# Layer 1 of a streaming encoder: halves swapped by a permutation product, query tiles projected inside the attention loop, output units begun in the drain

**Trace summary.** How to read it: one execution, slowest core, us unless ns; L and a number is a source line. 1 busy time by engine, 2 the same in 40 slices (tenths; PEclk the granted TensorE clock), 3 DMA queues, 4 the chain that set the end, 5 groups by cost and what they waited for, 6 DMA issues and landing times.

```text
span 782.2 us, 14461 instructions; the slowest of 8 cores (775.1 to 782.2 us)
## 1 busy us (share of the span) xinstructions
PE 695.9 (89%) x4687; PEld 652.0 (83%) x4687; DVE 477.8 (61%) x974; ACT 366.0 (47%) x782; POOL 131.8 (17%) x153
## 2 busy tenths in 40 slices
PE   3899999667689999989999999999849899999995
PEld 3788879555578899989999999998827799999995
DVE  3782115776772768778877777885596415434444
ACT  5755118545663646343454444355866434222222
POOL 1357107681100010100000000000345300000000
PEclk9999999978989999999999999999958999999999
DMA  8832233204201555334445443447720078878800
GB/s 268 224 109 82 79 95 117 80 24 122 55 1 57 161 145 159 110 106 136 136 160 151 132 130 125 138 136 279 245 101 3 1 219 261 263 266 269 276 12 36
DMA packets 29209, 106.95 MB, mean 137 GB/s; under 512 B 3616, under 2 KB 4080, under 8 KB 28624
## 3 DMA queue, kind: packets, MB, share of 16 engines
q1 hardware_dynamic: 27296, 99.18, 39.9%
q0 software_dynamic: 1840, 6.85, 3.2%
HBM read 101.66 MB, written 2.52 MB: 133 GB/s over the span
## 4 chain that ended last, share of the span: by engine, by line
PE 59%; DVE 17%; issue 10%; ACT 6%; DMA 4%; POOL 2%; DVEq 1%; SPq 0%; ACTq 0%; POOLq 0%
PE PS L1339 24%; PE PS L1360 13%; PE PS L1417 6%; PE PS L1631 6%; DVE wlo L917 5%; DVE conv L920 4%; DMA whi<-whi 2%; PE PS L1527 2%; PE PS L1713 2%; DMA wraw<-w 2%; ACT whi L587 2%; PE PS L1577 1%; DVE v1T L917 1%; PE PS L1497 1%; PE PS L1512 1%
## 5 line engine op out<-in xcount | busy, mean ns | idle before, releaser
L917 DVE TENSOR_TENSOR wlo<-wraw,whi 128x1024 fp32r<-128x1024 f32 x90 | 111.2, 1247 | 43.7 <-ACT whi L587 43.7
L1339 PE MATMUL PS<-xhi,whi 128*128 128x322 f32 x368 | 116.1, 316 | 0.0
L1339 PE MATMUL PS<-xhi,wlo 128*128 128x322 f32 x368 | 114.5, 311 | 0.0
L1339 PE MATMUL PS<-xlo,whi 128*128 128x322 f32 x368 | 114.3, 311 | 0.0
L587 ACT CAST whi<-wraw 128x1024 fp32r<-128x1024 f32 x92 | 94.0, 1043 | 25.5 <-PEq L1422 10.7
L1360 PE MATMUL PS<-x,wbig 128*128 128x146 f32 x704 | 91.4, 287 | 0.0
L1360 PEld LDWEIGHTS PS<-x,wbig 128*128 128x128 f32 x704 | 89.2, 190 | 0.0
L1339 PEld LDWEIGHTS PS<-xlo,whi 128*128 128x128 f32 x368 | 69.9, 190 | 0.3
L1339 PEld LDWEIGHTS PS<-xhi,wlo 128*128 128x128 f32 x368 | 69.7, 189 | 0.0
L1339 PEld LDWEIGHTS PS<-xhi,whi 128*128 128x128 f32 x368 | 69.3, 188 | 0.3
L1339 PE MATMUL PS<-hhi,whi 128*128 128x320 f32 x176 | 57.1, 324 | 13.6 <-DVE resid L917 13.2
(11 more groups left out here) (230 smaller groups left out, 1504.5 us busy)
## 6 DMA issues: line engine op xcount, KB each, us to landing
wraw<-w SPq DMA_DIRECT2D x92, 512.0 KB, 3.9
wbig<-w SPq DMA_DIRECT2D x82, 512.0 KB, 4.8
xraw<-xt SPq DMA_DIRECT2D x3, 1024.0 KB, 15.9
whi<-whi SPq DMA_DIRECT2D x6, 256.0 KB, 4.6
resid<-xf POOLq DMA_DIRECT2D x1, 1288.0 KB, 11.5
xraw<-xt SPq DMA_DIRECT2D x2, 512.0 KB, 6.5
out_v<-values POOLq DMA_DIRECT2D x1, 768.0 KB, 8.5
invc<-invc POOLq DMA_DIRECT2D x1, 644.0 KB, 5.3
```

Source lines behind the costliest of these rows:

```text
L917: return nc.vector.tensor_tensor(dst, a, b, op)
L1339: last = nc.tensor.matmul(dst, w, x, start=start and i == 0, stop=stop and i == 2, skip_group_check=check)
```

**Timings so far.**

| what | value |
|---|---|
| time, median of three runs | 785.72 us |
| the profiled execution | 783.85 us |
| its span on the slowest core | 782.2 us |
| TensorE busy | 695.9 us (89%) |
| VectorE busy | 477.8 us (61%) |
| ScalarE busy | 366.0 us (47%) |
| GpSimd busy | 131.8 us (17%) |
| query units on TensorE | 547.2 to 563.7 us |
| first scores of the loop | 570.3 us |
| first output unit | 623.15 us |

**Computes.**

```python
def rope(x, pos):
    ...
    x1, x2 = xf[..., :d // 2], xf[..., d // 2:]
    return jnp.concatenate([x1 * cos - x2 * sin, x2 * cos + x1 * sin], axis=-1).astype(x.dtype)

def odd_mixer(h, pos, k_cache, v_cache, w_in, b_in, w_out, sink):
    z = h @ w_in + b_in
    q, k, v = jnp.split(z, [C_HEADS * C_DH, C_HEADS * C_DH + C_KV * C_DH], axis=-1)
    q = rope(q.reshape(B, S, C_KV, C_GROUP, C_DH), pos)
    k = rope(k.reshape(B, S, C_KV, C_DH), pos)
    ...
    o = swa_prompt(q, k, v, sink)      # softmax over scores and one sink per head, times v
    ...
    return o @ w_out, k_all[:, -C_CACHE:], v_all[:, -C_CACHE:]
```

**Patch.** The swapped halves of keys and queries now come from a product with a permutation matrix built at the start, and VectorE multiplies them by the sines straight from PSUM, with a swapped bias added. Three query units run ahead of the loop; the others are placed in its steps 0, 2, 4, 6 and 8, each with its rotation. Keys are parted by ScalarE and VectorE from the rotated tile itself, one key head at a time, and the four transfers go; GpSimd lays the plain copies of the queries beside the masks, which VectorE did. The first six of eight blocks of the first four output units are multiplied in the last steps of the loop, the other two after it. ScalarE loads its table for Sqrt before the norm ahead of the mixer. One PSUM bank instead of two takes the product with the values. The cut diff leaves out memory layout, the host's swapped bias and the rotation of layer 0.

```diff
+O1_EARLY = 6
...
         RK1 = len(ROPES)
-        ROPES += [dict(unit=UK1, src=k1z[:, :], n=N0, cos=cosf[:, :], sin=sinf[:, :], dst=K1[:, :], bias=P_BIN + 8)]
-        RQ1 = len(ROPES)
-        ROPES += [dict(unit=UQ1 + t, src=usum[:, 0, t % 2, :], n=N1, cos=cosq1[:, :], sin=sinq1[:, :],
-                       dst=q2T[:, t, :], bias=P_BIN + t) for t in range(KT)]
 
...
                 sp.dma_start(wbig[:, slot], io["w"][n]).then_inc(S(f"f_in{i % NB}"), 16)
-                if i == NB - 1:
-
-                    sp.wait_ge(S("r_add"), RK1 + 1)
-                    for g in range(C_KV):
-                        for half in (0, 64):
-                            sp.dma_start(kd[half:half + 64, g, 0:N0], K1[64 * g:64 * g + 64, :]).then_inc(S("kd"), 16)
...
+            for c in range(4):
+                last = nc.gpsimd.tensor_copy(swap[:, 32 * c:32 * c + 32], ident[:, 32 * (c ^ 1):32 * (c ^ 1) + 32])
+            last.then_inc(S("swap"), 1)
...
-            pool.dma_start(kd[:, :, N0:KEYS1], io["kc1"]).then_inc(S("kc1_in"), 16)
+            pool.dma_start(kd[:, :, :], io["kc1"]).then_inc(S("kc1_in"), 16)
             pool.dma_start(vc1[:, :], io["vc1"]).then_inc(S("kc1_in"), 16)
             for dst, src in ((cosf, io["cos"][:, F0:KV]), (sinf, io["sin"][:, F0:KV]), (cosq1, io["cosq1"]), (sinq1, io["sinq1"])):
                 pool.dma_start(dst[:, :], src).then_inc(S("tab1_in"), 16)
             query_masks()
-            rope(RK1)
-            for t in range(KT):
-                rope(RQ1 + t)
-            pool.wait_ge(S("r_add"), RK1 + 1)
+            def query_rope(t):
+
+                pool.wait_ge(S("q_sin"), t + 1)
+                tt(q2T[:, t, :], rt[:, t % 2, 0:N1], zs[:, t % 2, 0:N1], ALU.add).then_inc(S("q_rope"), 1)
+                pool.wait_ge(S("q_rope"), t + 1)
+                for odd in range(2):
+                    nc.gpsimd.tensor_copy(q2m[HALVES[odd], t, odd], q2T[HALVES[odd], t]).then_inc(S("q2_beside"), 1)
+                    pool.wait_ge(S("q2_beside"), 2 * t + odd + 1)
+
+            pool.wait_ge(S("k1_add"), 1)
             pool.dma_start(out["k1"], K1[:, :]).then_inc(S("st"), 16)
+            query_rope(0)
+            query_rope(1)
             pool.wait_ge(S("v1_ev"), 2)
             pool.dma_start(out["v1"], v1[:, 1:3, :]).then_inc(S("st"), 16)
             for q, (t, i) in enumerate(O_STEPS):
+                if q == 0:
+                    query_rope(2)
+                if q % 2 and (q + 5) // 2 < KT:
+                    query_rope((q + 5) // 2)
...
+            nc.scalar.activation(so_c[0:1, 0:1], epsT[0:1, 0:1], ACT.Sqrt)
...
-            act.wait_ge(S("w_used"), UV1 + 1)
+            act.wait_ge(S("w_used"), UK1)
             for odd in range(2):
                 rows = HALVES[1 - odd]
                 nc.scalar.copy(k1lo[rows, odd], maskA1[rows].unsqueeze(1).to_broadcast([64, C_KV, KEYS1])).then_inc(S("k1_mask"), 1)
-            rope(RK1)
-
-            def key1_hi():
-
-                act.wait_ge(S("kc1_in"), 32)
-                act.wait_ge(S("kd"), 64)
-                nc.scalar.copy(k1hi[:, :, :], kd[:, :, :]).then_inc(S("kd_hi"), 1)
+            act.wait_ge(S("kc1_in"), 32)
+            nc.scalar.copy(k1hi[:, :, N0:KEYS1], kd[:, :, :]).then_inc(S("kd_hi"), 1)
+
+            def key1_hi(g):
+
+                act.wait_ge(S("k1_add"), 1)
+                for odd in range(2):
+                    last = nc.scalar.copy(k1hi[HALVES[odd], g, 0:N0], K1[HALVES[g], :])
+                last.then_inc(S("k1_hi"), 1)
 
             def query_hi(t):
 
-                act.wait_ge(S("r_add"), RQ1 + t + 1)
+                act.wait_ge(S("q_rope"), t + 1)
+                if t == 0:
+                    act.wait_ge(S("w_used"), UV1 + 1)
                 for odd in range(2):
                     last = nc.scalar.copy(q2[HALVES[odd], t, odd], q2T[HALVES[odd], t])
                 last.then_inc(S("q2_hi"), 1)
 
-
+            key1_hi(0)
             act.wait_ge(S("kv1_r"), 2)
             identity(v1T[:, :], v1T[:, :], bias=col(P_BIN + 9)).then_inc(S("v1_t"), 1)
-            for t in range(KT):
-                rope(RQ1 + t)
-                if t >= 2:
-                    query_hi(t - 2)
-                if t == 3:
-                    key1_hi()
+            query_hi(0)
+            query_hi(1)
+            key1_hi(1)
...
-                    nc.scalar.copy(y2[:, t, NQ1 * tile:NQ1 * tile + NQ1], PS[:, 6 + i % 2, 0:NQ1]).then_inc(S("o_hi"), 1)
+                    nc.scalar.copy(y2[:, t, NQ1 * tile:NQ1 * tile + NQ1], PS[:, 6, 0:NQ1]).then_inc(S("o_hi"), 1)
...
-                if q < 2:
-                    query_hi(KT - 2 + q)
+                if q % 2 and (q + 3) // 2 < KT:
+                    query_hi((q + 3) // 2)
...
             def query1_lo(t):
 
-                if t in (1, 3):
-                    dve.wait_ge(S("kd_hi"), 1)
-                    rows = HALVES[t // 2]
-                    tt(k1lo[rows, t // 2], kd[rows], k1hi[rows].bitcast(F32), ALU.subtract).then_inc(S("kd_lo"), 1)
                 dve.wait_ge(S("q2_hi"), t + 1)
                 for odd in range(2):
                     a, b = HALVES[odd], HALVES[1 - odd]
                     tt(q2[b, t, odd], q2T[a, t], q2[a, t, odd].bitcast(F32), ALU.subtract).then_inc(S("q2_lo"), 1)
 
-                    nc.vector.tensor_copy(q2m[a, t, odd], q2T[a, t]).then_inc(S("q2_beside"), 1)
+            def query1_cos(t):
+
+                dve.wait_ge(S("w_used"), UQ1 + t + 1)
+                if t >= 2:
+                    dve.wait_ge(S("q_perm"), t - 1)
+                    dve.wait_ge(S("q_rope"), t - 1)
+                tt(usum[:, 0, t % 2, :], PS[:, 6 if t == 1 else 7, 0:N1], rB[:, bass.ds(own[0], N1)], ALU.mult).then_inc(S("q_sum"), 1)
+                dve.wait_ge(S("q_sum"), t + 1)
+                stt(rt[:, t % 2, 0:N1], usum[:, 0, t % 2, :], col(P_BIN + t), cosq1[:, :], ALU.add, ALU.mult)
+
+            def query1_sin(t):
+
+                dve.wait_ge(S("q_perm"), t + 1)
+                stt(zs[:, t % 2, 0:N1], PS[:, 6 if t == 1 else 7, QSW:QSW + N1], col(P_BSW + t), sinq1[:, :], ALU.add, ALU.mult) \
+                    .then_inc(S("q_sin"), 1)
+
+            def key1_lo(g):
+
+                dve.wait_ge(S("k1_hi"), g + 1)
+                for odd in range(2):
+                    last = tt(k1lo[HALVES[odd], odd, g, 0:N0], K1[HALVES[g], :], k1hi[HALVES[g], g, 0:N0].bitcast(F32), ALU.subtract)
+                last.then_inc(S("kd_lo"), 1)
 
             own.append(nc.s_assert_within(dve.value_load(shift[0:1, 0:1]), SHIFTS[0], SHIFTS[-1], skip_runtime_bounds_check_because="the host lays out one of SHIFTS"))
             norm_inverse(1)
 
-            for bank, dst in ((0, k1z), (1, v1T)):
-                dve.wait_ge(S("w_used"), UK1 + bank + 1)
-                tt(dst[:, :], PS[:, bank, 0:N0], rB[:, 0:N0], ALU.mult).then_inc(S("kv1_r"), 1)
-            rope(RK1)
-            for t in range(KT):
-                dve.wait_ge(S("w_used"), UQ1 + t + 1)
-                if t >= 2:
-                    dve.wait_ge(S("r_sw"), RQ1 + t - 1)
-                    dve.wait_ge(S("r_cos"), RQ1 + t - 1)
-
-                tt(usum[:, 0, t % 2, :], PS[:, 2 + t % 4, 0:N1], rB[:, bass.ds(own[0], N1)], ALU.mult).then_inc(S("q_sum"), 1)
-                if t >= 3:
-                    query1_lo(t - 3)
-                rope(RQ1 + t)
-                if t == 5:
-                    dve.wait_ge(S("v1_tr"), 1)
-                    nc.vector.tensor_copy(v1[:, 1:3, :], PS[:, 1, P:3 * P].rearrange("p (b c) -> p b c", b=2)).then_inc(S("v1_ev"), 1)
-                    nc.vector.tensor_copy(v1[0:V1_BLOCKS[0][1], 0, :], PS[0:V1_BLOCKS[0][1], 1, 0:P]).then_inc(S("v1_ev"), 1)
+            dve.wait_ge(S("w_used"), UK1 + 1)
+            tt(k1z[:, :], PS[:, 0, 0:N0], rB[:, 0:N0], ALU.mult).then_inc(S("kv1_r"), 1)
+            dve.wait_ge(S("tab1_in"), 64)
+            dve.wait_ge(S("kv1_r"), 1)
+            stt(rt[:, 0, 0:N0], k1z[:, :], col(P_BIN + 8), cosf[:, :], ALU.add, ALU.mult)
+            dve.wait_ge(S("k1_perm"), 1)
+            stt(zs[:, 0, 0:N0], PS[:, 2, 0:N0], col(P_BSW + 8), sinf[:, :], ALU.add, ALU.mult).then_inc(S("k1_sin"), 1)
+            dve.wait_ge(S("k1_sin"), 1)
+            tt(K1[:, :], rt[:, 0, 0:N0], zs[:, 0, 0:N0], ALU.add).then_inc(S("k1_add"), 1)
+            dve.wait_ge(S("kd_hi"), 1)
+            for odd in range(2):
+                rows = HALVES[odd]
+                last = tt(k1lo[rows, odd, :, N0:KEYS1], kd[rows], k1hi[rows, :, N0:KEYS1].bitcast(F32), ALU.subtract)
+            last.then_inc(S("kd_lo"), 1)
+            dve.wait_ge(S("k1_add"), 1)
+            dve.wait_ge(S("w_used"), UV1 + 1)
+            tt(v1T[:, :], PS[:, 1, 0:N0], rB[:, 0:N0], ALU.mult).then_inc(S("kv1_r"), 1)
+            key1_lo(0)
+            query1_cos(0)
+            query1_cos(1)
+            query1_sin(0)
+            dve.wait_ge(S("v1_tr"), 1)
```

(139 more changed lines are left out.)

**Estimate beforehand.** Once the loop runs, TensorE itself was taken as the limit. The terms 14.6 + 4 + 1.5 - 2.5 - 5.5 - 5 - 2 gave 5.1 us, with table and transfers 6.5 us off 785.7: 779 us, range 770 to 788.

**Outcome.** Change in run time: +0.81%.

The changed kernel takes 791.66 us (median; 784.34 before in the same runs). The ratio is 1.0081 with a 95% interval of 1.0044 to 1.0119: slower by 0.8%. Both medians count one execution that came out much longer than the rest (846.42 before, 818.4 after), as now and then happens with either kernel; the ratio leaves these out. The profiled execution took 788.79 us, its slowest core, core 4, 787.2 us.

A forecast was written before the change was run, and what follows sets the result against it.

The forecast's parts named there:

- Low clock: 4 us won back where TensorE had been waiting, 2 us left: Ahead of the loop, half clock stretched TensorE's work by about 4 us, counted as regained; 2 us of low clock stay.
- The strongest way to the other side: Short gaps ahead of the loop drop the clock; four query units (+8 us), first scores (+4 us); near 791, no chance given.
- First scores some 12 us earlier, with 5.5 us of new waits ahead of them: Ahead of the loop: first scores at about 558 us, while VectorE works through keys, values and two tiles in order.
- 14.6 us of idle time gone, 5.5 and 5 us of new waits: TensorE's 14.6 us idle between 563.0 and 586.5 us goes; new waits: 5.5 us ahead of first scores, 5 left for VectorE.
- The five query units moved fill gaps in the first six steps: In the loop: five units, 10 us, fill gaps only in the first six steps; the last two lengthen the loop.
- 1.5 us from output units begun in the drain: In the drain: output units begun there give about 1.5 us; the rest of that work only moves.
- 2.5 us for the swap products: On TensorE: nine small products replace ScalarE's swap copies and cost about 2.5 us, the keys' wider one counted double.
- The gain that was taken for the table and the transfers: Sqrt table loaded ahead and the keys' transfers gone: raise the sum from 5.1 us to 6.5 us.

**Why the prediction was wrong.**

The prediction was a gain of 6.5 us, to 779 us with a range of 770 to 788; measured were 791.66 us, 0.8% slower.

**The main cause of the outcome: the granted clock of TensorE fell to half, the 1.2 GHz level, while TensorE had work to do in the loop and in the drain.** Before the change it was at half for 23.9 us (core 7), in which TensorE was busy for 12.7, and full from there to the ConvFFN; after the change it was at half for 30.6 us, and TensorE was busy for 28.9 of them. With nothing but idle products put into the gaps of the changed kernel, the clock stayed at 1.00 on seven cores and fell once, for 3.4 us, on the eighth, and the time came to 783.93 us, ratio 1.0001 to the kernel before instead of 1.0081: the whole loss went, with every wait of the changed kernel kept. The mixer of layer 1, from the first query unit to the ConvFFN, took 93.3 us before the change (core 7), 100.3 after it and 93.1 with the gaps filled.

Point by point:

- *Low clock: 4 us won back where TensorE had been waiting, 2 us left.* This is the term that failed: in place of a net gain of 2 us, work at half clock more than doubled (12.7 to 28.9 us, above). On the slowest core the first two pairs of steps ran at 0.62 and 0.66 and took 9.1 and 10.1 us; filled, at 1.00, they took 7.1 and 7.5, so low clock cost 4.6 us there alone. The drain ran at 0.84 and 0.67, for which the sum had no term. What such a drain costs shows with all eight query units ahead of the loop and two PSUM banks for the product with the values: its 149 products took 16.4 us at 1.00 on one core and 20.9 at 0.76 on another, in one execution.
- *The strongest way to the other side: short gaps ahead of the loop drop the clock, four query units and the first scores run at half speed, 791 us.* That this number agrees with the measured one is luck. Ahead of the loop and in the first scores the clock was 1.00; in the loop two query units ran at half (4.23 us each on the slowest core instead of 2.23), and more than half of the work at low clock stood in the later steps and in the drain, which nothing in the forecast names.
- *First scores some 12 us earlier, with 5.5 us of new waits ahead of them.* They came 10.7 us after the first query unit instead of 23.1, so 12.4 us earlier. This step held, and the waits were shorter than forecast: 3.2 us on the slowest core (6.70 us less 3.47 busy).
- *14.6 us of idle time gone, 5.5 and 5 us of new waits.* The sum of these came out: over the mixer TensorE's idle time fell by 4.0 us (core 7, 18.2 to 14.2), where they come to 4.1. It came out by luck, as the waits ahead of the scores were shorter, and inside the loop no idle time went: 9.3 us before, 9.5 after.
- *One PSUM bank for the product with the values.* The sum left it out. Put alone into the kernel before, it took that kernel from 785.23 to 790.80 us (ratio 1.0109). It adds seven waits of 2.1 us in all; after five of them, of 0.24 us or less each, the clock fell in the drain, which grew from 13.3 to 18.3 us (core 7), and the output units behind it from 18.1 to 19.6. It is not enough to explain the changed kernel: with two banks given back once the query tiles are done, the ratio was still 1.0079, with the clock falling in or just ahead of the drain on seven cores of eight.
- *The five query units moved fill gaps in the first six steps.* They hardly did, as the idle time inside the loop shows. From the first to the last even scores the loop took 38.8 us before and 54.3 after. With the gaps filled, at full clock, it took 48.4: 9.6 more than before, up to 1.3 of it idle products (those of two later steps; the ones ahead of query units end before the wait there does), for 10 us of query units and about 2 us of swap products. Each unit in the loop waits until VectorE has taken the tile before it out of the one bank (8.8 us in all on the slowest core), and VectorE waits in turn for the units (11.5 us); while the units lasted, pairs of steps took 7 to 8 us, at full clock too. Most of what the early start won is given back here. Putting the units ahead again, with the rest kept, gave only 789.78 us; the clock still fell, to 0.71 in the loop and 0.76 in the drain of the slowest core.
- *1.5 us from output units begun in the drain.* This was too small: without them the kernel took 795.79 us, ratio 1.0133 against 1.0081, so they are worth about 4 us.
- *2.5 us for the swap products.* Near: with the gaps filled, at full clock, they took about 3.0 us, each counted from its start to that of the next product. The gain that was taken for the table and the transfers shows nowhere as a step of its own.

The Trainium skill, page "TensorE: Matmul & The Clock Gate", section "A second HAM failure mode: psum-queue depth-cycling", tells of a bf16 kernel in which cycling through PSUM banks makes TensorE pause between groups of products "frequently enough that HAM oscillates" (HAM is its name for the block that gates the clock). The kernel before with one value bank, in float32, fits it: 0.74 in its drain, with seven waits of 0.5 us or less for the copy of the output, against 1.00 with two banks.

What stays open: why one core keeps its clock and another loses it with the same instructions (16.3 us at 1.00 and 20.8 at 0.75 in one drain, in one execution), and what the changed kernel would take with two banks for the query tiles in the loop, which no run has. Nor was the kernel before run with its own gaps filled, so whether the change gains anything at full clock is not shown. An estimate says that it does not: in two drains of the same products, 8.4 us of work at half clock made TensorE busy 15.11 us instead of 11.63, and 10.2 us of it 19.41 instead of 14.90, so each such us costs 0.41 to 0.44. That puts 5 to 6 us of the 93.3 before and 12 to 13 of the 100.3 after down to low clock, and leaves about 88 us for either kernel, if the waits keep their length.

**What to carry to other kernels.**

Work put into the gaps of an engine whose clock can fall when its work is thin, as here (1.00 with the gaps filled, 0.62 to 0.84 without), has to be weighed at both clocks: read the granted clock stretch by stretch, and ask not only how much work a stretch gains but whether the stretches beside it become thinner. Where a buffer is taken from one stage to serve another (here a PSUM bank), cost its waits as gaps that may lower the clock of all that follows, and not as their own length: put alone into the kernel before, 2.1 us of waits went with 7.2 us more of the mixer (core 7) and 5.6 us of time. Filling the gaps with idle products is a cheap test of such a theory, and here it was the only edit that brought the time back.

**What was not expected of the hardware.**

In the kernel before with one value bank, the clock fell with no long wait just ahead of it: the new waits before the fall were of 0.24 us or less, and the longest other one there, of 1.2 us, the kernel before had in its drain too and went through at 1.00. Within one execution, cores with the same program differed by up to 7.3 us over the mixer (91.1 to 98.4 us, with all query units ahead of the loop and two banks for the product with the values), the clock in their records going with it, so the slowest of eight cores is drawn from a spread that none of the terms of a sum by durations holds.
